# Forget and query features of a hybrid decoder step from high and low parts of weights and u

### What is the reference?

```python
u = rmsnorm(h, n_mix_pre)
proj = u @ w_in          # split into q, k, v, iq, ik, iw, hq, hf, hi, hgate
...
f = lb + (1.0 - lb) * sigmoid(hf)
logf, k = log(f), 1.0 - f
qf = silu(hq) * HG_KDIM ** -0.5
# recurrence over chunks: S, o from qf, k, logf and v = hi
...
score = einsum('bqh,bqhs->bqs', iw, relu(einsum('bqhd,bsd->bqhs', iq, ik_all) * IDX_DIM ** -0.5))
# the top keys by score are kept; attention runs over those
...
h = h + rmsnorm(concat([att, rmsnorm(o_hg, hg_norm) * silu(hgate)]) @ w_out, n_mix_post)
```

### What was edited?

The blocks of hf and hq become split blocks: ScalarE writes their high parts to two buffers in memory of later tensors (`mix_hi`), VectorE the low parts over the slots. u gets a high and a low part too (`u2_hi`, `u2_lo`). Two slots more, 5 and 6, hold hq, in memory that the recurrent state is loaded into later; the state's load therefore waits for hq. The order on the engines changes as well: the last two rotations of iq move between the transposes of the pages; Silu of hq moves behind the relus of the prompt's scores; and the relus of the first 128 tokens get a buffer of their own (`relu_p0`), so that ScalarE no longer waits for the scores of the other 128.

```diff
@@ -52,8 +52,8 @@
         ring(0, [(L, kind, i) for kind in ("iq", "kvi") for i in range(2)])
-        loads.extend((name, n % 2) for n, name in enumerate(
-            (L, kind, i) for kind in ("hf", "hq", "q", "hi", "hgate") for i in range(2)))
+        loads.extend(((L, kind, i), i + (5 if kind == "hq" else 0))
+                     for kind in ("hf", "hq", "q", "hi", "hgate") for i in range(2))
         loads.extend(((L, "out", i), slot) for i, slot in enumerate((0, 1, 4, 2)))
@@ -380,8 +380,10 @@
                    for i, b in enumerate((4, 5, 0, 3))]
+        slots += [place(f"slot{5 + i}", [P, WORDS], at=blocks_at + 4 * WORDS * (4 + i)) for i in range(2)]
         slot_lo = [place(f"slot{i}_lo", [P, WORDS], F32R, at=at) for i, at in enumerate(
-            (slots_at, slots_at + 4 * WORDS, blocks_at + 4 * WORDS, blocks_at + 8 * WORDS, blocks_at + 12 * WORDS))]
+            (slots_at, slots_at + 4 * WORDS, blocks_at + 4 * WORDS, blocks_at + 8 * WORDS, blocks_at + 12 * WORDS,
+             blocks_at + 16 * WORDS, blocks_at + 20 * WORDS))]
         ple_raw, ple_lo = (place(f"ple_{a}", [P, WORDS], dt, at=ffn_small) for a, dt in (("raw", F32), ("lo", F32R)))
@@ -424,8 +426,13 @@
             (blocks_at + 6 * 4 * WORDS, work_at + 4 * HG * T, blocks_at, blocks_at + 2 * 4 * WORDS))]
+        mix_hi = [place(f"mix{i}_hi", [P, WORDS], F32R, at=at) for i, at in enumerate(
+            (work_at, blocks_at + 6 * 4 * WORDS))]
+        u2_hi = place("u2_hi", [P, KT, T], F32R, at=shared + 4 * 3 * HG * T)
+        u2_lo = place("u2_lo", [P, KT, T], F32R, at=mixed_at)
         p_tok = place("p_tok", [P, 3, PD], at=work_at)
         relu_p = place("relu_p", [P, NH, 256], at=work_at)
+        relu_p0 = place("relu_p0", [P, NH, 128], at=mixed_at + 4 * 4 * T)
         relu_s = place("relu_s", [P, 4, KEYS_S], at=work_at + 4 * 2 * HG * T)
@@ -449,6 +456,8 @@
                 return out_hi[name[2]][:, :]
+            if name[1] in ("hf", "hq"):
+                return mix_hi[name[2]][:, :]
             return slot_hi[SLOT_OF[name]][:, 0:size_of(name)]
@@ -460,11 +469,12 @@
         tokens_in = sig("tokens_in")
-        slot_in = [sig(f"slot{i}_in") for i in range(5)]
+        slot_in = [sig(f"slot{i}_in") for i in range(7)]
         ple_in = sig("ple_in")
...
         u_ready, u_lo_ready = sig("u_ready"), sig("u_lo_ready")
+        u2_hi_ready, u2_lo_ready = sig("u2_hi_ready"), sig("u2_lo_ready")
         square_ready, square_added = sig("square_ready"), sig("square_added")
@@ -532,7 +542,7 @@
         def is_split(name):
-            return name is not None and name[1] in ("gateup1", "down1", "out", "gateup2", "down2", "ple")
+            return name is not None and name[1] in ("gateup1", "down1", "hf", "hq", "out", "gateup2", "down2", "ple")
 
@@ -644,6 +654,7 @@
                 st = w("state_hgrn", L).rearrange("l b h d e -> d (l b) h e")
+                wait_of(sp, tile_done, L, "hq", 1)
                 for b in range(0, SEQS, 2):
@@ -950,6 +961,8 @@
                 make_u(L, 1, 2)
+                wait_of(act, u_ready, L, 1, KT - 1)
+                act.activation(u2_hi[:, :, :], u[:, :, :], ACT.Copy).then_inc(*named(u2_hi_ready, L))
                 root_of(L, "x", 1)
@@ -957,20 +970,23 @@
                 act.activation(pT_hi[:, :, :], pT[:, :, :], ACT.Copy).then_inc(*named(pT_hi_ready, L))
+                split_hi((L, "hf", 0))
                 for k in range(4):
...
                          lambda b: b.rearrange("p (n t) -> p n t", n=4))
+                split_hi((L, "hf", 1))
                 for k in range(4):
...
 
+                wait_of(act, tile_done, L, "hf", 0)
+                split_hi((L, "hq", 0))
                 wait_of(act, mix_read, L, "hf", 1, 1)
                 act.activation(hb[:, :, :], hk[:, :, :], ACT.Sigmoid).then_inc(*once(hg_exp))
+                wait_of(act, tile_done, L, "hf", 1)
+                split_hi((L, "hq", 1))
                 auxa(L, "kT", kT[:, :], lambda b: b[:, 0:T])
                 auxa(L, "ikT", ikT[:, :], lambda b: b[:, 0:T])
-
-                wait_of(act, mix_read, L, "hq", 1, 1)
-                act.activation(scaled[1][:, :, :], hq[:, :, :], ACT.Silu).then_inc(*once(hg_exp))
 
@@ -979,12 +995,13 @@
 
-                act.wait_ge(scored.sem, scored.at(L, EV["score1"]))
                 for n in range(2):
                     act.wait_ge(big_done.sem, big_done.at(L, BIG["idx"] + 5 + n))
-                    act.activation(relu_p[:, 4 * n:4 * n + 4, 0:128],
+                    act.activation(relu_p0[:, 4 * n:4 * n + 4, :],
                                    ps[:, 4 + n % 2, :].rearrange("p (h k) -> p h k", h=4),
                                    ACT.Relu, scale=HD ** -0.5).then_inc(*once(big_read_act))
+                wait_of(act, mix_read, L, "hq", 1, 1)
+                act.activation(scaled[1][:, :, :], hq[:, :, :], ACT.Silu).then_inc(*once(hg_exp))
                 for n in range(4):
@@ -1284,6 +1301,9 @@
 
+                wait_of(dve, u2_hi_ready, L)
+                dve.tensor_tensor(u2_lo[:, :, :], u[:, :, :], u2_hi[:, :, :].bitcast(F32), ALU.subtract
+                                  ).then_inc(*named(u2_lo_ready, L))
                 column_of(L, "x", 1)
@@ -1304,12 +1324,16 @@
                         rope_feature(L, raw_iq, iq, iq_s, t - 1, f"rot_iq{t - 1}")
+                split_lo((L, "hf", 0))
                 for j in (2, 3):
                     rope_feature(L, raw_iq, iq, iq_s, j, f"rot_iq{j}")
+                split_lo((L, "hf", 1))
 
...
                         feature_tile("hf", i, k, hk)
+                    if i == 0:
+                        split_lo((L, "hq", 0))
 
@@ -1317,6 +1341,7 @@
                                   own_token[:, :, :], ALU.mult).then_inc(*once(auxd_read))
+                split_lo((L, "hq", 1))
 
@@ -1338,7 +1363,8 @@
                             dve.wait_ge(big_read_act.sem, big_read_act.at(L, n))
-                        ins = dve.scalar_tensor_tensor(out=score[:, :], in0=relu_p[:, h, 0:keys],
+                        relu = relu_p[:, h, :] if t else relu_p0[:, h, :]
+                        ins = dve.scalar_tensor_tensor(out=score[:, :], in0=relu,
                                                        scalar=iw_tok[:, t, h:h + 1],
@@ -1791,15 +1817,25 @@
 
-                if k == 0 and first == 0:
+                split = is_split((L, kind, i))
+                if k == 0 and first == 0 and split:
+                    wait_of(pe, u2_lo_ready, L)
+                    wait_of(pe, lo_ready, L, kind, i)
+                elif k == 0 and first == 0:
                     wait_of(pe, slot_in[SLOT_OF[L, kind, i]], L, kind, i)
...
                 s = slots[SLOT_OF[L, kind, i]][:, :].rearrange("p (k n) -> p k n", k=KT)
+                c128 = slice(128 * k, 128 * k + 128)
                 for c in range(first, end):
-                    ins = pe.matmul(bank, s[:, c, 128 * k:128 * k + 128], u[:, c, :],
-                                    start=(c == 0), stop=(c == KT - 1))
+                    if split:
+                        hi, lo = (t.rearrange("p (k n) -> p k n", k=KT) for t in (hi_of((L, kind, i)), lo_of((L, kind, i))))
+                        pe.matmul(bank, hi[:, c, c128], u2_hi[:, c, :], start=(c == 0), stop=False)
+                        pe.matmul(bank, hi[:, c, c128], u2_lo[:, c, :], start=False, stop=False)
+                        ins = pe.matmul(bank, lo[:, c, c128], u2_hi[:, c, :], start=False, stop=(c == KT - 1))
+                    else:
+                        ins = pe.matmul(bank, s[:, c, c128], u[:, c, :], start=(c == 0), stop=(c == KT - 1))
                 if end == KT:
@@ -1901,13 +1937,12 @@
                 key_tiles(L, lambda t: rotation(L, "iq", raw_iq, t - 1) if t else None)
-                rotation(L, "iq", raw_iq, 2)
-                rotation(L, "iq", raw_iq, 3)
-
                 wait(caches_in, caches_in.at(L, 16 * 32))
...
                     for k in range(4):
+                        if k == 2:
+                            rotation(L, "iq", raw_iq, 2 if name == "kpages" else 3)
                         bank = auxa(L, f"{name}{k}")
```

### Where does the old version spend its time?

How to read it: one execution, slowest core, us unless ns; L and a number is a source line. 1 busy time by engine, 2 the same in 40 slices (tenths; PEclk the granted TensorE clock), 3 DMA queues, 4 the chain that set the end, 5 groups by cost and what they waited for, 6 DMA issues and landing times.

```text
span 1627.8 us, 24123 instructions
## 1 busy us (share of the span) xinstructions
PE 1576.6 (97%) x9964; PEld 1439.4 (88%) x9964; DVE 879.0 (54%) x1307; ACT 606.7 (37%) x894; POOL 482.2 (30%) x387
## 2 busy tenths in 40 slices
PE   7999999999999999999899999999999999999997
PEld 6999998668659999999899999966676799999996
DVE  4756432358753856534676553241787447564455
ACT  4533332231453532344653323222324454333363
POOL 1555201213101455400345441021321035553011
PEclk9999999999988999999999999999998799999998
DMA  8455455362134555465335545633521435555530
GB/s 236 131 156 147 125 148 129 119 140 74 52 97 112 140 151 155 123 169 174 104 104 145 141 130 148 173 108 89 143 65 33 130 104 156 155 156 146 147 122 33
DMA packets 375793, 208.02 MB, mean 128 GB/s; under 512 B 50426, under 2 KB 372900, under 8 KB 375556
## 3 DMA queue, kind: packets, MB, share of 16 engines
q1 hardware_dynamic: 373732, 199.13, 45.3%
q0 software_dynamic: 1664, 5.54, 1.2%
q10 hardware_dynamic: 288, 1.81, 0.3%
HBM read 199.60 MB, written 6.85 MB: 127 GB/s over the span
## 4 chain that ended last, share of the span: by engine, by line
PE 90%; ACT 4%; DVE 4%; issue 1%; DMA 0%; POOL 0%; SPq 0%; POOLq 0%; DVEq 0%; ACTq 0%
PE ps L1694 19%; PE ps L1695 18%; PE ps L1696 18%; PE ps L1801 8%; PE ps L1685 4%; PE ps L1975 2%; PE ps L1887 2%; PE ps L1660 1%; PE ps L1702 1%; PE ps L1706 1%; PE ps L1703 1%; PE ps L2183 1%; PE ps L2155 1%; PE ps L2185 1%; PE ps L2187 1%
## 5 line engine op out<-in xcount | busy, mean ns | idle before, releaser
L1151 DVE TENSOR_TENSOR slot_lo<-slot,slot_hi 128x2048 fp32r<-128x2048 f32 (+1 forms) x160 | 324.5, 2031 | 204.0 <-ACT slot_hi L848 203.7
L848 ACT ACTIVATE slot_hi<-slot 128x2048 fp32r<-128x2048 f32 (+1 forms) x160 | 272.6, 1704 | 397.3 <-DMA slot<-in_w_f_up 280.4
L1694 PE MATMUL ps<-u_hi,slot_hi 128*128 128x320 f32 x1344 | 419.2, 312 | 0.3 <-DVE slot_lo L1151 0.3
L1695 PE MATMUL ps<-u_lo,slot_hi 128*128 128x320 f32 x1344 | 414.2, 308 | 0.0
L1696 PE MATMUL ps<-u_hi,slot_lo 128*128 128x320 f32 x1344 | 413.4, 308 | 0.0
L714 POOL TENSOR_TENSOR hidden_tmp<-gate_out,up_out 128x320 f32<-128x320 f32 x88 | 224.9, 2555 | 267.0 <-ACT gate_out L913 266.7
L1694 PEld LDWEIGHTS ps<-u_hi,slot_hi 128*128 128x128 f32 x1344 | 252.1, 188 | 0.8 <-issue 0.8
L1696 PEld LDWEIGHTS ps<-u_hi,slot_lo 128*128 128x128 f32 x1344 | 252.4, 188 | 0.0
L1695 PEld LDWEIGHTS ps<-u_lo,slot_hi 128*128 128x128 f32 x1344 | 251.9, 187 | 0.0
L1695 PE MATMUL ps<-hidden_lo,slot_hi 128*128 128x320 f32 x704 | 217.8, 309 | 0.0
L1696 PE MATMUL ps<-hidden_hi,slot_lo 128*128 128x320 f32 x704 | 217.8, 309 | 0.0
(11 more groups left out here) (302 smaller groups left out, 2147.2 us busy)
## 6 DMA issues: line engine op xcount, KB each, us to landing
slot<-in_w_f_gate SPq DMA_DIRECT2D x88, 512.0 KB, 4.0
slot<-in_w_f_up SPq DMA_DIRECT2D x88, 512.0 KB, 5.4
slot<-in_w_f_down SPq DMA_DIRECT2D x64, 704.0 KB, 4.5
slot<-in_w_in SPq DMA_DIRECT2D x16, 1024.0 KB, 5.3
slot<-in_w_in SPq DMA_DIRECT2D x32, 256.0 KB, 4.5
slot<-in_w_ple_gate SPq DMA_DIRECT2D x8, 1024.0 KB, 5.0
state<-in_state_hgrn SPq DMA_DIRECT2D x8, 512.0 KB, 6.6
slot<-in_w_out SPq DMA_DIRECT2D x16, 256.0 KB, 4.0
```

What stands on the lines that cost most here:

```text
L848: act.activation(hi_of(name), slots[SLOT_OF[name]][:, 0:size_of(name)], ACT.Copy).then_inc(*named(hi_ready, *name))
L1151: dve.tensor_tensor(lo_of(name), slots[SLOT_OF[name]][:, 0:size_of(name)], hi_of(name).bitcast(F32), ALU.subtract).then_inc(*named(lo_read ...
L1694: pe.matmul(bank, hi(k), rhs_hi[k], start=(k == 0), stop=False)
L1695: pe.matmul(bank, hi(k), rhs_lo[k], start=False, stop=False)
```

### How fast was the old version?

| what | us |
|---|---|
| median of 3 runs | 1626.15 (1626.04 to 1630.51) |
| the profiled execution | 1629.55 |
| span of the profile | 1627.8 |
| TensorE (PE) busy | 1576.6 (97%) |
| VectorE (DVE) busy | 879.0 (54%) |
| ScalarE (ACT) busy | 606.7 (37%) |
| GpSimd (POOL) busy | 482.2 (30%) |

### What was predicted before the run?

TensorE, busy 97% of the span, was taken as the bound; 13.6 us from cheaper products plus 2.8 us from removed relu waits, about 16 us saved, gave 1610 us, range 1602 to 1619.

### Faster or slower?

New time over old: 0.9888, so faster.

The changed kernel took 1608.66 us, the median of 4 runs (1602.50 to 1613.51), against 1626.35 us (4 runs, 1626.04 to 1630.51): a ratio of 0.9888, 95% interval 0.985 to 0.9926, 17.7 us less. The profiled execution took 1605.35 us, with a span of 1603.3 us and a mean granted clock of 0.980; that of the kernel before had a span of 1627.8 us and a clock of 0.973.

What follows compares the result with a forecast made beforehand.

Steps and rivals of the forecast that it cites:

- the sum: Over both layers, 13.6 us from cheaper feature products plus 2.8 us from relu waits: about 16 us saved.
- The products: Forget and query features: 96 split products take about 14.0 us in place of 17.4, saving 6.8 us a layer.
- The entry: Before the first forget product: an estimated 1.5 us delay about cancels 1.36 us that TensorE no longer waits.
- The copy: Second forget block's copy, in ScalarE's chain of page copies: an estimated 1.5 us of delay.
- The rotations: Ahead of the forget products: TensorE no longer waits 1.36 us for the rotation.
- The index part: Behind the features: relu waits of 1.30 and 1.27 us go, 1.2 us comes back; about 1.4 us a layer won.
- a shift of about 1.2 us: Moved Silu and separate buffer give back an estimated 1.2 us ahead of the sample relus.
- the way to a slower kernel: TensorE waits for both copies of all four blocks, 34 us over both layers, giving 1644 us; slower had chance 0.03.

### Why was the prediction right?

1608.66 us were measured where 1610 us had been forecast, in a range of 1602 to 1619, and the main cause is the one forecast: cheaper products. The 32 full-precision products of hf took 17.23 us and those of hq 17.43 us; as 96 products on high and low parts they take 14.16 and 14.28 us, and in either kernel TensorE has no wait inside these stretches. With plain products put back, the copies for the split left out and the new order kept, the kernel took 1619.7 us; with the split kept and the old order put back it took 1615.2; the kernel before took 1627.2 beside them. Executions differ in the clock that TensorE was granted, so the span times the mean granted clock, roughly the span at full clock, is the fairer measure: 1583.8 us before, 1571.4 changed, 1580.6 with plain products, 1574.1 with the split in the old order. By it the products carry 9 to 10 of 12.4 us. But the terms of the sum were off, one in sign, and the clock was not in it.

- **The products, forecast at 6.8 us a layer, gave 6.2** (36.53 to 30.33 us from the first hf product to the first index score, in both layers). The forecast took the busy time of the plain hf products, 17.39 us, which includes the tail of the last one, 0.16 us past the start of the next work, and 0.146 us for a split product; from start to start the plain ones take 17.23 us and a split one 0.1475 us (14.16 / 96). A plain product takes 17.23 / 32 = 538 ns, 3.65 times a split one. The Trainium skill, FP8 and Floating Point Precision, TensorE Precision Notes, says that a true FP32 product makes four passes; by that alone three would save a quarter, 4.3 us of 17.23 (an estimate from that page). The trace gives 3.07: the measurement decides. Taken as four passes a plain product has 135 ns a pass, and a split product takes 147.5. In the split stretch the weight loads are busy all the time, in the plain one they are not; that they set the pace of the split products is likely but was not tested. The windows are of the changed kernel, then of the one before: window, length, busy us (instructions) of PE, PEld (weight loads), DVE, ACT, POOL, then granted clock, DMA share, GB/s.

```profile
303.40:317.50 14.10, 14.10 (x98) 14.10 (x97) 7.83 (x9) 4.05 (x4) 10.22 (x17) 1.00 0.42 105
```

```profile
304.40:321.60 17.20, 17.20 (x66) 12.08 (x66) 1.47 (x3) 2.02 (x3) 4.94 (x9) 1.00 0.29 86
```

- **The entry (from the spread of the root of u's mean square to the first hf product), forecast as a draw (1.36 us of a wait for a rotation of iq won, an estimated 1.5 us for the copy of the second hf block lost), gave 1.29 us a layer.** The entry was 23.10 us before and is 21.81 now. The copy was sized well enough: with plain products and no copies the entry is 20.53 us, so the copies cost 1.28 us. The rotations were undersized: with their old place put back and the split kept, the entry grew by 2.63 us. Their own products, 0.70 us for each of the two, now also run while TensorE would wait for ScalarE's copies of the transposed pages.
- **The index part (from the first index score to the first q product), forecast to win 1.4 us a layer, lost 0.35** (12.14 to 12.49 us in layer 0, both at full clock). This is the step that failed. The separate relu buffer did take away the 1.27 us behind the scores. Of the 1.30 us in front of the second group of scores, which were put down to Silu, 0.67 us stayed when Silu had gone. And Silu was counted as a shift of about 1.2 us, with its table load (the loading of the function's tables into ScalarE) left out: where Silu stood before, the 1.28 us load ran while ScalarE waited for hq; between the relus, load and Silu together hold ScalarE for 2.55 us, and TensorE waits 2.13 us before the third pair of sample scores. With Silu alone put back ahead of the relus and the separate buffer kept, the part took 11.01 us, 1.13 less than before and 1.48 less than in the changed kernel, and the kernel 1605.3 us. The Trainium skill, ScalarE: Activation LUTs, What ACT_TABLE_LOAD costs, puts a load at about 1283 ns and adds a drain of about 1380 ns. The trace's load of 1.28 us agrees; no such drain is seen, as the load starts 0.02 us and Silu 1.31 us after the relu's end.
- **The copies, feared as the way to a slower kernel, are hidden but for that 1.28 us.** In layer 0 u's high part (2.32 us on ScalarE) and low part (2.83 us on VectorE) end 5.9 us before VectorE is needed for the next step, and neither hf nor hq waits for a low part. No run made the second hf block's copy earlier, so whether the 1.28 us can be had is open.
- **The clock, not in the sum, gave the rest.** The three terms come to 7.14 us a layer, 14.3 us; by span times clock the change is worth 1583.8 - 1571.4 = 12.4 us. The medians differ by 17.7, so about 3 to 5 us are left for a higher granted clock: 0.975 to 0.982 in the runs of the changed kernel against 0.972 to 0.976 in nine runs of the one before. In the two profiled executions, 24.5 us apart, it is more: from the first recurrence product of layer 0 to the spread of the root behind the first feed-forward block of layer 1, where the change alters no instruction of TensorE, the kernel before took 698.35 us and the changed one 693.33 (windows in this order, entries as above):

```profile
357.69:1056.04 698.35, 685.64 (x4504) 649.83 (x4504) 397.08 (x555) 273.12 (x399) 224.62 (x158) 0.97 0.47 128
```

```profile
350.86:1044.19 693.33, 680.41 (x4504) 644.66 (x4504) 397.00 (x555) 273.75 (x399) 224.66 (x158) 0.98 0.47 128
```

The instructions are the same in number; the clock is 0.97 (before) and 0.98. Whether the change raises the clock, or the executions that were timed fell well, is not settled. With the split kept and the old order put back the clock was 0.972 to 0.976, as before; with the new order it was 0.974 to 0.980 with plain products and 0.975 to 0.980 with Silu put back ahead. That points at the order, but the ranges overlap and no run tested the order alone for its clock; the changed kernel's own runs differ by 11 us in span while their span times clock agrees within 0.5 us.

So it is partly luck that the total came out 1.3 us from the forecast: a sum too large by 2 us and a clock that was left out cancelled.

### What carries over to other kernels?

Where TensorE runs plain float32 products back to back, three products on high and low parts cost 0.82 of one here, and copies on idle engines stayed hidden as long as none stands in a chain that frees TensorE's banks. Count a function's table load with the function when moving it: ahead of a wait it is hidden, between two consumers of PSUM banks it is not. To compare versions half a per cent apart, compare stages at equal clock, or span times granted clock, not medians of a few runs; the two agree only roughly (14.3 and 12.4 us here).

### What was not expected of the hardware?

Executions of the changed kernel differed by 11 us (1602.50 to 1613.51), and the granted clock accounts for it: span times clock lay between 1571.2 and 1571.7 us in all four, closer than the 0.8 us either way to which the recorded clock fixes it. In the changed kernel TensorE fell to the lower of its two levels, 1.2 of 2.4 GHz, after a stretch in which it was busy for 1.49 of 4.00 us, with a wait of 2.14 us in it. With this wait and a later one filled by products that nothing reads, TensorE was busy for 3.39 us of that stretch, the clock stayed at the upper level behind it, and the kernel took 1600.1 us, less than the changed kernel's fastest run, 1602.5. Behind the later wait the clock fell all the same, although TensorE was busy for 5.89 of 6.00 us; why is open.
